# A hybrid delta-rule layer on eight cores: early blocks' projections done among the prefix blocks, stored and loaded back

## The chip, the cores and the metric

One Trainium2 chip, all 8 cores. Each core runs the same program on its own half sequence: core 2b on the first half of batch entry b, core 2b+1 on the second. The metric is the device time in microseconds of the slowest core; lower is better.

## The reference, cut to what matters

```python
h = adaln(x, g_norm_mix, shift_m, scale_m)
p = h @ w_in                       # 1024 -> 3592: gate_b, gate_c, h_conv, q, k, v, z, a, bt
ya = gate_b * causal_depthwise_conv(gate_c * h_conv, conv_w_mix)      # then a norm over groups of 64
qkv = silu(causal_depthwise_conv(concat([q, k, v]), conv_w_qkv))
q = l2_normalize(heads(q)); k = l2_normalize(heads(k))                # 4 heads of 128
beta = sigmoid(bt); g_dec = -exp(a_log) * softplus(a + dt_bias)
o = chunked_gated_delta_rule(q, k, v, g_dec, beta)                    # a state runs through the sequence
yb = rms_norm(o, g_dn_out) * silu(z)
x = x + gate_m * (concat([ya, yb]) @ w_out)
h = adaln(x, g_norm_ffn, shift_f, scale_f)
gt, up = split(h @ w_gate_up)                                         # hidden 2816
x = x + gate_f * ((silu(gt) * up) @ w_down)
return adaln(x, g_norm_final, shift_o, scale_o)
```

Batch 4, sequence 8192, width 1024. Only the delta rule's state couples distant tokens; everything else needs the few tokens just before.

## The kernel before, in words

A block is 512 tokens (4 tiles or chunks of 128). A core runs 16 blocks: 0 to 7 are the prefix, the half sequence ahead of its own (masked out on cores that hold a first half), for which only the state is worked out; 8 to 15 are its own, with output.

What a block does, by step name:
- `norm` (ACT Square with a sum, L1617), `norm_x` (ACT scaling, L1623), `norm_T` (PE transposes, L565; ACT L1636 and DVE L1248 write h1T, or h2T for the second norm).
- `proj` (L576: K, V, and Q for own blocks, 8 matmuls of 512 columns per head), `ab`, `conv_k` (L617, by diagonal weights), `conv_v` (L628), `ksq` (ACT square of k and q, L1666), `sumsq`, `k_tok` (transposes of k), `scal0` to `scal3` (small vectors of the decays, with ACT's Exp and Ln).
- `rows`, `decay`, `attn`: the decayed products of k with k and of q with k, with Exp on ACT (L1709, L1717, L1721).
- The chunk chain: `lane` (DVE solves 16 x 16 triangles in a layout reached through DRAM: M out, lane_M in, lane_dr out, T in), `base`, three `merge` levels, then the state: `st_p`, `st_v`, `st_s`, `st_o`, `o_x`. Chunk c+1 runs three slots behind chunk c.
- Own blocks alone: `z_gate`, `proj_h`, `proj_c`, `conv_m`, `gate_b`, `gate_y` (the mix branch; L576, L582, L789), `o_T` (L811), `out_proj` (L822), the second norm, the feed-forward `ffn_g` and `ffn_u` (L576 with `arena,ring`), `ffn_down` (L851), `final`.

Every engine has one in-order program, written by walking one list of steps; the generator `order` makes that list with `weave`, which mixes several lists evenly. For prefix block b it weaves its projections with the end of block b-1's chunk chain. Conditioning jobs (`ada`, 16 of them, L555), casts of the weights to bf16 in DRAM (48, on POOL's queue) and folds of gates into w_out and w_down (30) are strewn among the prefix blocks. Block 8 has a stage of its own. From block 9 on there is one iteration per block b, with p = b-1:

```python
yield from ld + weave(proj_kv(b) if p > nblk_pre else [], [("o_T", p, c) for c in range(NT)] + late)
yield from op[:2] + [n2[0], op[2], n2[1], n2[4], op[3], n2[2], n2[5], n2[3], n2[6]]
...
yield from weave(rest[:2] + [n2[7]] + rest[2:4] + n2T, prep[:at])
yield from weave(rest[4:13], prep[at:])
yield from weave(rest[13:], dec)
yield from norm_later(weave(ffn_steps(p), sum(chunk_steps(b, 3), []), [("gap",)] * 2 + nxt_n + [("gap",)] + nxt_T + [("gap",)] * 4))
```

So block b's projections and mix branch lie between block p's output transposes, output projection and second norm, and block b's chunk chain lies in block p's feed-forward. Block 15 has nothing beside its own output stages.

SP issues nearly all transfers, in order, with its waits in between: x tiles, the weights of a ring of four 1 MB slots (each load waits for the last use of its slot, up to four ahead), the M and lane transfers, and the output. The residual's x tiles (`x_load` with f = 1) stand behind the third output store of the block before. In the prefix slots 0 and 1 hold the K and V weights, and slots 2 and 3 are the conditioning jobs' staging. PSUM has two pools of four banks taken in turn: "d" for projections and feed-forward, "n" for convolutions and the chain.

## Time and profile before

| | us |
|---|---|
| median of 3 runs | 2705.52 |
| lowest and highest | 2696.85, 2964.52 |
| span of the profiled execution, slowest core | 2695.0 |
| spans of the eight cores | 2666.7 to 2695.0 |

The profiled execution's own time isn't listed apart from these runs; its span lies 1.85 us under the lowest of them, and that difference is taken for what lies around it. The profile page has the busy time of the engines over the whole span, and the span in 40 slices. Since the program has three sorts of stretch (prefix blocks, block 8, iterations), the windows and the order in time are of more use than the page's totals. A matmul's span covers its whole way through the array, so spans of neighbours overlap.

### The profile page before, as it was taken

How to read it: one execution, taken by the hardware profiler on the slowest of the kernel's cores; microseconds unless marked ns; L12 is line 12 of the kernel's file. 1: busy time of each engine (PE TensorE's matmuls, PEld its weight loads, DVE VectorE, ACT ScalarE, POOL GpSimd, SP SyncE). 2: the span in 40 equal slices, each digit the busy share in tenths (PEclk: the TensorE clock that was granted, in tenths of full speed). 3: DMA queues.
4: the chain of work that ended last, by engine and by line, in shares of the span. 5: the costliest groups of instructions: out<-in, count | busy, mean ns of one | idle time of the engine just before them, and what ended most of it. 6: DMA issues, size and time to landing. Idle time of an engine off the chain costs nothing.

```text
span 2695.0 us, 49166 instructions; the slowest of 8 cores (2666.7 to 2695.0 us)
## 1 busy us (share of the span) xinstructions
PE 2347.2 (87%) x15796; PEld 1281.9 (48%) x16040; DVE 1323.5 (49%) x2785; ACT 981.4 (36%) x1661; POOL 284.8 (11%) x573
## 2 busy tenths in 40 slices
PE   4778877767786899999999999999999999999898
PEld 2434544445554454454545445454544545454443
DVE  1236656566567445534634553563455356345512
ACT  1433454434543442352244225224422522441221
POOL 2200011000001110111011010101101010110100
PEclk9888888978797999999999999999999999999999
DMA  8844577555423326444463544446354444625434
GB/s 196 179 113 138 140 185 191 133 131 142 128 84 88 110 83 187 147 137 142 126 189 89 183 138 143 142 126 189 87 176 143 147 142 126 197 80 154 164 115 132
DMA packets 361171, 380.29 MB, mean 141 GB/s; under 512 B 80944, under 2 KB 314672, under 8 KB 360928
## 3 DMA queue, kind: packets, MB, share of 16 engines
q1 hardware_dynamic: 350688, 355.78, 43.1%
q0 software_dynamic: 10240, 21.35, 6.0%
q8 instruction: 142, 2.33, 0.4%
q14 instruction: 101, 0.83, 0.1%
HBM read 364.35 MB, written 52.95 MB: 155 GB/s over the span
## 4 chain that ended last, share of the span: by engine, by line
PE 59%; DMA 12%; DVE 10%; issue 8%; SPq 5%; ACT 4%; POOL 1%; DVEq 1%; ACTq 0%; POOLq 0%
PE ps L576 24%; PE ps L851 9%; PE ps L582 4%; PE ps L822 4%; SPq L971 3%; DMA ring<-wout_bf 3%; PE ps L555 3%; PE ps L617 2%; DMA arena<-w_down 1%; PE ps L708 1%; DMA arena<-b_bc 1%; PE ps L565 1%; DMA ring<-w_ada 1%; DMA arena<-lane_dr 1%; PE ps L628 1%
## 5 line engine op out<-in xcount | busy, mean ns | idle before, releaser
L576 PE MATMUL ps<-arena,ring 128*128 128x512 bf16 x2746 | 625.1, 380 | 5.4 <-DVE arena L1248 1.5
L576 PE MATMUL ps<-h1T,ring 128*128 128x512 bf16 (+1 forms) x1817 | 417.4, 378 | 21.6 <-DVE h1T L1248 10.5
L576 PEld LDWEIGHTS ps<-arena,ring 128*128 128x128 bf16 x2816 | 269.7, 98 | 302.0 <-issue 3.9
L851 PE MATMUL ps<-ring,arena 128*128 128x512 bf16 x1363 | 327.8, 384 | 2.1
L576 PEld LDWEIGHTS ps<-h1T,ring 128*128 128x128 bf16 x1888 | 179.4, 100 | 208.0 <-issue 32.1
L1787 ACT ACTIVATE arena<-ps 128x512 f32<-128x512 f32 x176 | 104.3, 597 | 431.5 <-PE ps L576 431.4
L1565 DVE TENSOR_TENSOR arena<-ps,arena 128x512 bf16<-128x512 f32 x176 | 121.3, 689 | 227.0 <-PE ps L576 212.1
L851 PEld LDWEIGHTS ps<-ring,arena 128*128 128x128 bf16 x1408 | 133.5, 99 | 139.3 <-issue 8.1
L1449 DVE TENSOR_TENSOR arena<-ps,cmb 128x512 bf16<-128x512 f32 x192 | 131.4, 686 | 94.7 <-PE ps L708 93.4
L1026 POOL TENSOR_TENSOR st<-st,prm 128x1 f32<-128x1 f32 (+2 forms) x192 | 163.7, 853 | 28.7 <-POOL st L1080 0.8
L555 PE MATMUL ps<-ring,arena 128*128 128x512 f32 x224 | 106.3, 630 | 39.4 <-DMA ring<-w_ada 39.3
L708 PE MATMUL ps<-arena 128*128 128x128 bf16 x768 | 83.2, 237 | 59.3 <-DMA arena<-lane_dr 44.6
L1647 ACT ACTIVATE arena<-ps 128x512 bf16<-128x512 f32 (+1 forms) x82 | 48.1, 586 | 223.8 <-PE ps L576 223.8
L1260 DVE CAST arena<-ps 128x512 bf16<-128x512 f32 (+1 forms) x82 | 55.4, 676 | 149.5 <-PE ps L576 149.1
L822 PE MATMUL ps<-ring,arena 128*128 128x512 bf16 x496 | 111.7, 379 | 11.8 <-DMA ring<-wout_bf 5.4
L582 PE MATMUL ps<-ring,h1T 128*128 128x512 bf16 x487 | 115.9, 379 | 2.1 <-issue 0.7
L708 PEld LDWEIGHTS ps<-arena 128*128 128x128 bf16 x768 | 63.3, 107 | 105.4 <-issue 80.8
L1080 POOL TENSOR_SCALAR st<-st 128x1 f32<-128x1 f32 x96 | 20.9, 218 | 863.2 <-ACT xsb L1617 862.4
L1738 ACT ACTIVATE arena<-arena 128x512 bf16<-128x512 f32 x64 | 40.3, 629 | 181.1 <-DVE arena L1497 181.1
L617 PE MATMUL ps<-arena,diagq 128*128 128x512 bf16 x367 | 100.1, 398 | 5.1 <-issue 2.1
L726 PE MATMUL ps<-arena 128*128 128x128 bf16 x768 | 80.4, 232 | 18.1 <-DVE arena L1484 10.5
L1617 ACT ACTIVATE xsb<-xin 128x1024 bf16<-128x1024 f32 x64 | 67.2, 1050 | 65.8 <-DMA xin<-x_pre 57.5
(203 smaller groups left out, 3424.5 us busy)
## 6 DMA issues: line engine op xcount, KB each, us to landing
ring<-wgu_bf SPq DMA_DIRECT2D x80, 1024.0 KB, 6.8
ring<-win_bf SPq DMA_DIRECT2D x59, 1024.0 KB, 7.1
ring<-wdn_bf SPq DMA_DIRECT2D x32, 1024.0 KB, 6.7
xin<-x_own SPq DMA_DIRECT2D x48, 512.0 KB, 6.3
ring<-w_ada SPq DMA_DIRECT2D x10, 2048.0 KB, 10.5
xin<-x_pre SPq DMA_DIRECT2D x32, 512.0 KB, 6.2
ring<-wout_bf SPq DMA_DIRECT2D x16, 1024.0 KB, 14.7
out<-arena SPq DMA_DIRECT2D x32, 512.0 KB, 3.4
```

The source lines that it names most:

```text
L555: mm = pe.matmul(t[:], lhsT=crep[:, kc, :], rhs=src[:, kc, :], start=(kc == 0), stop=(kc == 7))
L576: mm = pe.matmul(t[:, 0:n], lhsT=wt[:, kc, j * P:(j + 1) * P], rhs=hT[:, kc, c0:TB], start=(kc == 0), stop=(kc == 7))
L582: mm = pe.matmul(t[:], lhsT=h1T[:, kc, c * P:(c + 1) * P], rhs=wt[:, kc, :], start=(kc == 0), stop=(kc == 7))
L617: mm = pe.matmul(bank[:], lhsT=diagq[:, cc, tap, :], rhs=qkvp[:, cc, 5 + tap:5 + tap + TB], start=(tap == 0), stop=(tap == 3))
L708: mm = pe.matmul(hs(t, h), lhsT=c4(M[set_of(b)], c)[:, h, :], rhs=c4(T, c)[:, h, :], start=not add, stop=not add or h == 3)
L822: mm = pe.matmul(t[:], lhsT=mixT[:, kc, tt * P:(tt + 1) * P], rhs=rtile(("o", b, hf))[:, kc, :], start=(kc == 0), stop=(kc == 7))
L851: mm = pe.matmul(psk(("fd", b, hf, tt))[:], lhsT=actT[:, J, tt * P:(tt + 1) * P], rhs=rtile(("d", b, hf, G))[:, j, :], start=(J == 0), sto ...
L971: sp.dma_start(out=T[16 * k:16 * k + 16, :, :].rearrange("p a (b c) -> p (a b) c", b=4)[:, :, 16 * k:16 * k + 16], in_=bass.AP(lane_dr.ten ...
L1026: pool.tensor_tensor(out=ap, in0=ap, in1=bass.AP(half.tensor, half.offset, [list(half.ap[0]), [0, n]]), op=ALU.pow).then_inc(*done)
L1449: dve.tensor_tensor(out=c4(W, c), in0=ps3(("y", b, c, lvl)), in1=bch(cmb[:, lvl - 4, :]), op=ALU.mult).then_inc(*W_dve.tick(b, c, lvl))
L1565: dve.tensor_tensor(out=actT[:, J, :], in0=psk(("fu", b, J))[:], in1=sl[:, J % 2, :], op=ALU.mult).then_inc(*fa_dve.tick(b, J))
L1787: act.activation(out=sl[:, J % 2, :], in_=psk(("fg", b, J))[:], func=AF.Silu).then_inc(*fs_act.tick(b, J))
```

## The change

- Blocks 8 to 12 (`early`, NE = 5) get their state-free part ahead of time. For blocks 8, 9, 10 (NEP = 3) it is woven into prefix blocks 5, 6, 7 (`e = E0 + b - nad`), for block 11 into block 8's preparation, for block 12 into block 8's chunk chain. It is the first norm, all seven projections, all convolutions, the mix branch and silu(z); a/b projections are kept in SBUF (`abE`).
- The results (q, k, v, yn, zs: 20 pieces of 128 x 512 bf16 per block) are written to staging tiles, five for blocks 8 to 10 and eight for 11 and 12, stored to DRAM by SP (`e_store`, two steps late) and loaded back in five transfers of 512 KB at the start of the block's iteration (`e_load`).
- Weights of early projections use ring slots 2 and 3 alone, two ahead, since slots 0 and 1 hold K and V. The conditioning jobs, which stage there, end with prefix block 4 (`nad` = 5, it was 6). 24 casts lie in blocks 0 to 4 and 24 in 5 to 8.
- The halo of block 8 (last tokens of the prefix) no longer comes from block 7's projections of 128 columns, which go away; `hx_*` steps norm the last tile of the prefix once more and project four tokens (160 matmuls of 4 columns).
- In the iterations of blocks 9 to 12 the projections, convolutions and mix branch are gone; squares of k and q, k transposes and scalars stand among output projection and second norm, and `rows`, `decay`, `attn` go into the feed-forward's weave.

The core of the diff (waits, events and the forms of the engines' step functions for loaded blocks are left out; the program's print above has the functions before):

```diff
+    NE = 5
+    NEP = 3
+    E0, E1 = nblk_pre, nblk_pre + NE
+    EL = E1 - 1
...
-        nad = min(nblk_pre - 1, 6)
-        ncb = nblk_pre - 1
+        nad = nblk_pre - NEP
...
+            slot = 2 + turns[0] % 2 if early(key[1]) and key[0] in ("pj", "z", "h", "c", "b") else turns[1] % NSLOT
...
+        def early_front(e):
+
+            def pj(t):
+                return ([("hx_proj", t)] if e == E0 else []) + [("halo_in", e, t)] + [("proj", e, t, h) for h in range(4)] + [("halo_out", e, t)]
+
+            z = [("z_gate", e, c) for c in range(NT)]
+            one = pj(0) + z[:2] + [("conv_k", e, 0, h) for h in range(4)] + pj(1) + z[2:]
+            one += [("conv_k", e, 1, h) for h in range(4)] + pj(2) + [("ab", e)] + [("conv_v", e, c) for c in range(NT)]
+            two = [("hx_proj", 3), ("hx_proj", 4)] if e == E0 else []
+            for j in range(4):
+                two += [("proj_h", e, j), ("proj_c", e, j)]
+            two += [("u_in", e), ("u_halo", e), ("conv_m", e, 0), ("conv_m", e, 1)]
+            for c in range(NT):
+                two += [("gate_b", e, c)] + ([("conv_m", e, c + 1)] if 1 <= c < 3 else []) + ([("gate_y", e, c - 1)] if c else [])
+            return with_stores(one), with_stores(two + [("gate_y", e, 3)])
...
+                    A = weave(proj_kv(b), extra[:n], casts[:2], lanes, tail, early_norm(e))
+                    A += [("norm_T", e, 0, kp) for kp in range(4)]
+                    A += weave(one, prep[:at], extra[n:], casts[2:4], body[:k])
+                    A += weave(two, prep[at:] + dec, casts[4:], body[k:], [("gap",)] + nxt_n) + nxt_T
...
+            yield from weave(tail + [("e_load", b, 0), ("e_load", b, 2), ("e_load", b, 1)], lanes, early_norm(E0 + NEP), casts[:1])
+            yield from [("norm_T", E0 + NEP, 0, kp) for kp in range(4)]
+            yield from weave(one, body, casts[1:])
+            yield from weave(two, prep + dec, end, [("e_load", b, 3), ("e_load", b, 4)] + early_norm(EL))
+            yield from [("norm_T", EL, 0, kp) for kp in range(4)]
+            lanes, late = chunk_steps(b, 3)
+            one, two = early_front(EL)
+            yield from norm_later(weave(one + two, lanes + late))
...
+                if early(b):
+                    yield from ld[:2] + weave([("e_load", b, 0), ("e_load", b, 2), ("e_load", b, 1)], [("o_T", p, c) for c in range(NT)] + late)
+                    yield from ld[2:] + [("e_load", b, 3), ("e_load", b, 4)]
+                    yield from weave(ops + [n2[7]] + n2T, prep)
...
+                delta = (dec if early(b) else []) + sum(chunk_steps(b, 3), [])
+                yield from norm_later(weave(ffn_steps(p), delta, [("gap",)] * 2 + nxt_n + [("gap",)] + nxt_T + [("gap",)] * 4))
```

What it does to PE's order in prefix block 6. Before, behind the a/b projection (L603; L617 is the k convolution, the rest the merges of block 5):

```order
L603 MATMUL ps<-wab,h1T 128x8 x32
L766 MATMUL ps<-arena 128x128 x4
L617 MATMUL ps<-arena,diagq 128x512 x4
L705 MATMUL ps<-identb 128x512
L708 MATMUL ps<-arena 128x128 x4
L617 MATMUL ps<-arena,diagq 128x512 x4
L719 MATMUL ps<-arena 128x128 x4
L726 MATMUL ps<-arena 128x128 x4
L705 MATMUL ps<-identb 128x512
L708 MATMUL ps<-arena 128x128 x4
```

After, at the same place (L719 and L724 are the early block's q projection and z, L787 its q convolution or block 6's k convolution, L878 to L899 the merges):

```order
L709 MATMUL ps<-identb,xsb 128x128 x32
L719 MATMUL ps<-h1T,ring 128x512 x24
L878 MATMUL ps<-identb 128x512
L881 MATMUL ps<-arena 128x128 x4
L719 MATMUL ps<-h1T,ring 128x512 x8
L787 MATMUL ps<-arena,diagq 128x512 x4
L892 MATMUL ps<-arena 128x128 x4
L899 MATMUL ps<-arena 128x128 x4
L724 MATMUL ps<-ring,h1T 128x512 x16
L787 MATMUL ps<-arena,diagq 128x512 x4
L878 MATMUL ps<-identb 128x512
```

Projections in groups of 8 to 24 matmuls of 512 columns now stand between the merge steps.

PE at the output projection of block 9, before (L822; L617 the convolutions of block 10, L582 its z, L565 the transposes of the second norm):

```order
L822 MATMUL ps<-ring,arena 128x512 x64
L617 MATMUL ps<-arena,diagq 128x512 x4
L582 MATMUL ps<-ring,h1T 128x512 x8
L617 MATMUL ps<-arena,diagq 128x512 x4
L582 MATMUL ps<-ring,h1T 128x512 x8
L617 MATMUL ps<-arena,diagq 128x512 x8
L582 MATMUL ps<-ring,h1T 128x512 x8
L617 MATMUL ps<-arena,diagq 128x512 x8
L582 MATMUL ps<-ring,h1T 128x512 x8
L617 MATMUL ps<-arena,diagq 128x512 x4
L565 MATMUL ps<-identb,xsb 128x128 x8
```

After (L995; L816 to L838 are sums, transposes and small vectors of block 10, L709 the transposes of the second norm, L719 the feed-forward, L845 a decay):

```order
L995 MATMUL ps<-ring,arena 128x512 x64
L816 MATMUL ps<-onesb,arena 128x1 x32
L824 MATMUL ps<-identb,arena 128x128 x4
L831 MATMUL ps<-sc,cst 128x16
L832 MATMUL ps<-sc,cst 128x16
L824 MATMUL ps<-identb,arena 128x128 x8
L709 MATMUL ps<-identb,xsb 128x128 x16
L824 MATMUL ps<-identb,arena 128x128 x4
L709 MATMUL ps<-identb,xsb 128x128 x16
L838 MATMUL ps<-identb,split 48x128 x3
L719 MATMUL ps<-arena,ring 128x512 x8
L845 MATMUL ps<-cmb,identb 128x512
```

The convolutions and projections that stood between output projection and feed-forward are gone, and the first decay step stands behind the feed-forward's first group.

ACT at the same place, before (L1617 Square of the second norm, L1623 its scaling, L1652 the convolution's silu):

```order
L1617 ACTIVATE xsb,st<-arena 128x1024 x2
L1623 ACTIVATE xsb<-arena,st 128x1024
L1617 ACTIVATE xsb,st<-arena 128x1024
L1623 ACTIVATE xsb<-arena,st 128x1024
L1617 ACTIVATE xsb,st<-arena 128x1024
L1623 ACTIVATE xsb<-arena,st 128x1024
L1652 ACTIVATE arena<-ps 128x512
```

After (L1956 to L1960 are `scal0`, L1939 squares of k and q, L1876 Square and L1893 scaling of the second norm, L1966 Ln, L1949 copies of k):

```order
L1956 ACTIVATE sc<-sc 128x32
L1958 ACTIVATE sc<-sc 128x32
L1960 ACTIVATE sc<-sc 128x32
L1939 ACTIVATE arena<-arena 128x512 x2
L1876 ACTIVATE xsb,st<-arena 128x1024
L1939 ACTIVATE arena<-arena 128x512 x3
L1876 ACTIVATE xsb,st<-arena 128x1024
L1939 ACTIVATE arena<-arena 128x512 x2
L1893 ACTIVATE xsb<-arena,st 128x1024
L1939 ACTIVATE arena<-arena 128x512
L1966 ACTIVATE sc<-ps 128x16
L1949 ACTIVATE arena<-ps 128x512
```

Eight squares of loaded k and q, which wait for the loads, now stand in ACT's order among the norm's instructions.

## Rows read from the trace of the kernel before

**Rows 1.** Page, first line and part 1: busy us (share) xinstructions.
```profile
span 2695.0 us, 49166 instructions; the slowest of 8 cores (2666.7 to 2695.0 us)
...
PE 2347.2 (87%) x15796; PEld 1281.9 (48%) x16040; DVE 1323.5 (49%) x2785; ACT 981.4 (36%) x1661; POOL 284.8 (11%) x573
```

**Rows 2.** Page, part 2: granted TensorE clock, tenths, 40 slices.
```profile
PEclk9888888978797999999999999999999999999999
```

**Rows 3.** Windows: us, busy of each engine (x), clock, DMA share, GB/s.
```profile
core 0: us, PE busy (x) PEld busy (x) DVE busy (x) ACT busy (x) POOL busy (x), PEclk, DMA share, GB/s
0.00:478.00 478.00, 349.26 (x2444) 205.50 (x2464) 218.72 (x528) 183.91 (x315) 64.22 (x156) 0.88 0.69 164
478.00:728.00 250.00, 182.64 (x1566) 118.57 (x1574) 154.61 (x368) 110.30 (x196) 19.95 (x43) 0.81 0.51 133
728.00:825.00 97.00, 83.62 (x707) 49.95 (x717) 58.94 (x145) 42.18 (x77) 0.22 (x1) 0.96 0.27 77
825.00:913.00 88.00, 59.35 (x464) 38.42 (x469) 63.30 (x142) 28.44 (x45) 17.76 (x31) 0.81 0.35 109
913.00:1833.00 920.00, 869.06 (x5661) 456.89 (x5764) 444.45 (x880) 337.70 (x565) 97.31 (x184) 0.99 0.46 138
```

**Rows 4.** PE in time, prefix block 6: start, us, line, xcount [idle <-releaser].
```profile
568.89 2.75 PE L576 MATMUL ps<-h1T,ring 128*128 128x512 bf16 x7 [3.46 <-DVE h1T L1248]
...
592.53 1.03 PE L603 MATMUL ps<-wab,h1T 128*128 128x8 bf16 x32
...
598.79 0.38 PE L708 MATMUL ps<-arena 128*128 128x128 bf16 x4 [2.87 <-DMA arena<-lane_dr]
...
610.81 1.95 PE L628 MATMUL ps<-diagq,arena 128*128 128x128 bf16 x32
...
612.59 0.39 PE L740 MATMUL ps<-arena 128*128 128x128 bf16 x4
...
647.43 2.78 PE L576 MATMUL ps<-h1T,ring 128*128 128x512 bf16 x7 [3.46 <-DVE h1T L1248]
```

**Rows 5.** PE in time, output projection of block 9 to that of 10.
```profile
1148.94 1.89 PE L822 MATMUL ps<-ring,arena 128*128 128x512 bf16 x8
...
1224.37 20.88 PE L576 MATMUL ps<-arena,ring 128*128 128x512 bf16 x94
...
1361.41 1.89 PE L576 MATMUL ps<-h1T,ring 128*128 128x512 bf16 x8
...
1385.89 1.89 PE L822 MATMUL ps<-ring,arena 128*128 128x512 bf16 x8 [0.23 <-DMA ring<-wout_bf]
```

**Rows 6.** PE from the last output transposes on, and DVE's residual row.
```profile
2535.29 1.50 PE L811 MATMUL ps<-identb,arena 128*128 128x128 bf16 x24
...
2540.95 6.96 PE L822 MATMUL ps<-ring,arena 128*128 128x512 bf16 x31 [2.41 <-ACT arena L1777]
2551.07 7.07 PE L822 MATMUL ps<-ring,arena 128*128 128x512 bf16 x31 [3.15 <-DVE arena L1559]
2564.59 3.57 PE L565 MATMUL ps<-identb,xsb 128*128 128x128 bf16 x32 [6.45 <-ACT xsb L1623]
...
2571.74 75.66 PE L576 MATMUL ps<-arena,ring 128*128 128x512 bf16 x341 [0.22 <-issue]
2647.24 38.15 PE L851 MATMUL ps<-ring,arena 128*128 128x512 bf16 x172
...
2550.24 1.29 DVE L1559 TENSOR_TENSOR arena<-ps,xin 128x512 f32<-128x512 f32 x2 [6.08 <-DMA xin<-x_own]
```

**Rows 7.** ACT groups by form: xcount | busy us, mean ns | idle.
```profile
L1666 ACT ACTIVATE arena<-arena 128x512 bf16<-128x512 bf16 x96 | 59.0, 636 | 0.0
...
L1691 ACT ACT_TABLE_LOAD x8 | 10.3, 1283 | 2.5 <-PE ps L643 2.4
```

**Rows 8.** DMA issues: xcount, KB each, median us to landing.
```profile
ring<-win_bf SPq DMA_DIRECT2D x59, 1024.0 KB, 7.1
...
ring<-wout_bf SPq DMA_DIRECT2D x16, 1024.0 KB, 14.7
```

551 lines of the change are left out of this document (377 added, 174 removed).

## The prediction

> **What bounds the kernel now.** I read the page's first part first: the matmuls' spans fill 87% of the span, DVE 49%, ACT 36% [rows 1]. Then the granted clock: 0.7 to 0.9 in the first third, 1.0 behind it [rows 2]. Then busy time by stretch, cut at the places where a block's projections or its output projection begin [rows 3]; then PE in order of time in one prefix block, in one whole iteration and at the end of the kernel [rows 4 to 6].
>
> Busy time flatters PE, since the spans of pipelined matmuls overlap, so I count what the array needs. At full clock the 176 matmuls of the last half of the last feed-forward take 38.15 us, 0.217 us for 512 columns [rows 6]; 32 matmuls of 128 columns take 612.59 - 610.81 = 1.78 us, 0.056 us each [rows 4]. With these two prices on every matmul that the program issues, the stretch 478 to 728 (prefix blocks 5 to 7) needs 46.9 + 40.1 + 45.2 = 132 us of its 250; 728 to 825 (block 8 up to its lane solve) needs 77 of 97; 825 to 913 (block 8's chunk chain) 44 of 88; and the four iterations from 913 to 1833 need 839 of 920. Inside an iteration the feed-forward (1224.37 to 1361.41) needs 128.0 of 137.0 [rows 5]. So PE binds behind 913 and idles in front of it: there the chain of small merges, lane round trip and state steps sets the pace, with waits of 2.87 us for the lane load and 3.46 us for h1T [rows 4], and the idle array also falls to 1.2 GHz (0.81 granted in 478 to 728) [rows 3].
>
> (The Trainium skill, Perfetto Trace Analysis, Identifying the Most-Contended Engine, calls matmul occupancy a poor measure of the distance to the roofline. By occupancy the 250 us of the three blocks had 27% free, 67 us, by columns 47%, 118 us. The change brings 222 us into the whole front: by the first figure nearly all of it would lengthen the front and the sum would be some 45 us higher, by the second it is the sum below.)
>
> **What is moved.** One early block holds 256 matmuls of 512 columns (seven projection groups and the q and k convolutions), 144 of 128 columns (v and mix convolutions, transposes) and the a/b projection (0.9 us): 55.5 + 8.0 + 0.9 = 64.4 us. For block 8 it stays in the front. For blocks 9 to 12 it leaves the iterations. The work isn't removed, so the gain is only what idle time it fills. Counted stretch by stretch, the program after needs 107.8, 103.2 and 102.6 us in prefix blocks 5 to 7, 92.8 for block 8's part, 68.2 for its chain (which now has block 12 woven in), and 609 in the four iterations: 151.5 each, and 3.4 more in the last, which prepares block 13.
>
> **Term 1, the first 478 us: +6 (0 to +10).** The 12 later conditioning jobs are spread over five blocks, not six, so one job of 6.9 us comes in. Ten fewer casts run there; I give them nothing.
>
> **Term 2, prefix blocks 5 to 7: +132 (+118 to +169).** Each has three parts. (a) K and V projections, the lane solve and now the early block's norm: before, 568.89 to 592.53 plus the a/b matmuls, 26 us [rows 4]; the norm has its loads, four Squares and four scalings in the same time, so 26 again. (b) The early block's transposes stand unwoven, and its first projection waits for h1T as a block's first does now: 3.5 us [rows 4]. (c) The rest needs 89.0, 84.9 and 87.2 us in dense groups of eight. How well is it filled? Below by 728 to 825 (77 of 97, 0.79), above by the feed-forward (128 of 137, 0.93) [rows 3, 5]. I take 0.89, nearer the feed-forward, because two matmuls in three are of its kind; DVE's load per time is alike (77 of 137 there, some 72 of 127 here) and ACT's about 75 of 127. In this 0.89 stand the loads that now come late: only two ring slots serve the early weights, so the c weights are asked for behind the last v store and land 7.1 us later [rows 8], with about 3.6 us of matmuls between, and b's are asked for when h's slot is free, with about 5: some 5 + 2 us a block. Sum: 129.5 + 124.9 + 127.5 = 382 against 250. Ends: 368 and 419. The removed 128-column projections of block 7 and the added halo projections (160 matmuls of 4 columns) are in the counts. The 100 stores of 128 KB go through five and eight staging tiles, one per 5 us or so, each like a matrix store; I cost them at nothing, hidden by the distance of two stores.
>
> **Term 3, block 8: +25 (+20 to +37) and +2 (-3 to +12).** First part: 26.5 us of norm and lanes over little matmul work, then 84.9 / 0.89 = 95.4: 122 against 97. Second part: the same chain took 88 us with PE at 44 and DVE busy 63.3 [rows 3]. 24 us of matmuls more fit into its idle time: 90.
>
> **Term 4, four iterations: -178 (-130 to -205).** Feed-forward: 132.3 us of matmuls now, since the decays are woven in; the 9 us of loss stay and DVE gets its decay products, so 144 (141 to 152). Ahead of it the projections covered the output transposes, the residual's load and the second norm. That cover goes. The last block shows the place without cover: transposes at 2535.29, output projection at 2540.95 with 3.15 us in its middle for the residual's load (DVE sees xin land at 2550.24), 6.45 us for xsb, first full-clock feed-forward matmul at 2571.74: 36.4 us for some 19 of work [rows 6]. SP asks for that load in the same place as there, behind the third output store. New here: ACT has eight squares of k and q of 0.636 us in its order ahead of most of the norm [rows 7], with Ln, Exp and four k transposes' copies, while two of the norm's scalings come earlier: 5.1 + 3 - 3 gives 41.5 (33 to 52). Queued behind a late k load on ACT are these squares, then the norm, then PE. One iteration: 41.5 + 144 = 185.5, four 742, against 920. The other queue moved past is SP's: five loads of 512 KB stand around the residual's, its first tiles still ahead.
>
> A rule against this part: the Trainium skill (ScalarE: Activation LUTs, What ACT_TABLE_LOAD costs and Rules for kernel authors) says to group calls by table set, a switch costing 1283 ns and a drain about as long again. The change puts Exp between Silus. The trace has the load at the same 1283 ns [rows 7]; the drain no row here isolates. By the order a feed-forward gets some 7 switches for 1. By the load alone that is 6 x 1.28 = 7.7 us of ACT in 144, hidden; with the page's drain 16 us, and the term might be some 5 us an iteration worse. The sum doesn't use it.
>
> **The sum.** 6 + 132 + 25 + 2 - 178 = -13 us against the profiled execution's span of 2695.0. Its own time is taken as the run of 2696.85, 1.85 us more; the median of the runs shown is 2705.5. On that median: 2692.
>
> **Rivals.**
> A, the front fills like a feed-forward. For it: the early work depends on nothing in the chain, and clock returns when PE doesn't idle. Against it: three bunches per block without cover. With 0.93, a first part of 24 us, chain unchanged and 182 us an iteration: 0 + 112 + 18 - 2 - 192 = -64, so 2641.
> B, late weights, slower. Place: c and b loads of each of five early blocks, on two ring slots. If the front's casts, folds, stores and norms slow them to the 14.7 us that the wout loads take now [rows 8], c waits 12 and b 10 us, 15 more than in the sum, times five = 75, and PE cools down in each, some 10 more: +72, 2777. Each us of landing costs ten, so it turns the sum to slower from 7.1 + 13 / 10 = 8.4 us, and passes 2% near 13. Against: other loads of these weights land in 7.1. The rule that all queues run on the same 16 engines and interleave (the Trainium skill, DMA: Bandwidth & Descriptors, Issuing engines are not separate DMA queues) would favour B; in 478 to 728 the DMA share is 0.51 [rows 3].
> C, the cover missed behind the output projection costs more than it gave: 52 + 152 = 204 an iteration, term 4 is -104: +61, 2766.
> D, the change doesn't fill anything: if early blocks add their full matmul time and the waits stay, the front grows by 222 and the gain is 178: +50, 2755.
>
> **Chances.** Sum and its surroundings 0.46, A 0.32, B 0.08, C 0.06, D 0.08. About 2% (54 us) can be told from no change. The ends of the terms add to -70 and +98, and all at one end is unlikely; 8 in 10 is 2630 to 2765. Faster by over 2% comes from A and the sum's lower side: 0.36; within 2%: 0.45; slower: 0.19.
>
> **What would show it.** Right: output projections of blocks 8 and 9 start near 1080 and 1265, about 185 us apart, against 233 now; from output transposes to feed-forward about 41 us with the longest PE wait on xsb or xin; granted clock over 0.95 in the middle of prefix blocks 5 to 7, each near 127 us; PE waits on win_bf of 3 to 5 us once or twice a block. Wrong: block 8's output projection before 1040 (A), waits on win_bf over 8 us (B), a gap over 50 us ahead of the feed-forward (C), prefix blocks over 140 us (D).

## The result and the profile after

The changed kernel takes 2848.78 us (median of 6 runs) against 2710.95 us of the kernel before in the same comparison: a ratio of 1.053, with a 95% interval of 1.048 to 1.057. It is slower by 5.3%, and the time lies above the predicted range of 2630 to 2765. Some runs were disturbed by a lower clock on one die: ratios and profiled executions leave them out, the two medians here don't, and e3, e4 and e6 below have one undisturbed run each and so no ratio.

The cores' spans and clocks of the kernel after:

```profile
core 0: 2813.5 us, clock 0.924
...
core 5: 2845.5 us, clock 0.916
...
die 0 (median of its cores): 2824.2 us, clock 0.921
die 1 (median of its cores): 2829.2 us, clock 0.920
```

The page's first part and the granted clock, to be held against [rows 1, 2]:

```profile
PE 2415.8 (85%) x16112; PEld 1301.6 (46%) x16112; DVE 1324.0 (47%) x2791; ACT 1018.4 (36%) x1682; POOL 287.0 (10%) x594
...
PEclk9777998897989798969989999999999999999999
```

Core 0 grew by 118.5 us (2695.0 to 2813.5), the mean over the cores by 147, and the slowest core by 150.5 (to 2845.5 on core 5). The page's shares show no new bottleneck engine: DVE and ACT stay under 50%. The clock digits are restless up to the 21st of the 40 slices, at about 1490 us. Where the time went is seen in the stretches of core 0, cut at the same places of the program as [rows 3]. After the whole prefix up to block 5 come blocks 5, 6 and 7, block 8 in two pieces, its chain up to the first out-projection, and the four shortened iterations:

```profile
core 0: us, PE busy (x) PEld busy (x) DVE busy (x) ACT busy (x) POOL busy (x), PEclk, DMA share, GB/s
0.00:481.00 481.00, 361.27 (x2493) 206.88 (x2493) 221.01 (x535) 184.39 (x316) 57.95 (x143) 0.90 0.58 154
481.00:652.00 171.00, 128.28 (x1086) 76.28 (x1086) 70.22 (x156) 69.46 (x117) 20.23 (x43) 0.85 0.49 128
652.00:802.00 150.00, 121.46 (x918) 70.55 (x918) 67.39 (x147) 67.34 (x114) 19.69 (x40) 0.87 0.50 134
802.00:946.00 144.00, 117.85 (x911) 68.77 (x911) 68.80 (x150) 56.85 (x99) 15.54 (x30) 0.90 0.46 123
946.00:971.00 25.00, 4.26 (x36) 3.57 (x37) 11.26 (x35) 11.35 (x16) 5.19 (x11) 0.50 0.53 126
971.00:1089.00 118.00, 100.00 (x796) 58.44 (x795) 56.57 (x125) 56.14 (x99) 15.16 (x28) 0.90 0.44 127
1089.00:1208.00 119.00, 87.98 (x657) 50.45 (x655) 65.07 (x144) 31.46 (x52) 15.52 (x27) 0.87 0.23 72
1208.00:1951.00 743.00, 659.78 (x4150) 340.83 (x4149) 379.08 (x780) 260.79 (x406) 53.36 (x113) 0.94 0.46 146
```

The four iterations take 743 us where 742 were predicted, against 920 before, and the first 481 us are 3 longer. So the loss is all in the front: 481 to 1208 is 727 us, against 435 (478 to 913) before and 594 predicted. Its PE busy time is 560 us against 326. PE's idle time there grew as well, from 109 to 167 us. What PE waited for in the front (total us, number of waits, longest), in the kernel after (L709 the transposes of a norm, L744 those of hx, L719 projections, L758 those of hx, L838 small vectors, L881 a merge, L913 a state step, L984 output transposes, L995 the output projection):

```profile
PE ps L709 <- ACT xsb L1893: 33.9, 7, 9.2
PE ps L913 <- ACT arena L2015: 23.5, 5, 12.2
PE ps L719 <- DMA ring<-win_bf: 19.3, 4, 6.2
PE ps L995 <- DMA ring<-wout_bf: 11.7, 1, 11.7
PE ps L719 <- DVE h1T L1475: 10.8, 7, 3.2
PE ps L758 <- DMA ring<-win_bf: 10.6, 2, 6.5
PE ps L838 <- DVE scx L1606: 10.1, 4, 2.9
PE ps L984 <- DVE arena L1772: 8.0, 1, 8.0
PE ps L881 <- DMA arena<-lane_dr: 7.9, 1, 7.9
PE ps L744 <- ACT xsb L1887: 7.4, 1, 7.4
```

and in the kernel before (478 to 913; L708 to L726 merges, L576 projections, L740 a state step):

```profile
PE ps L708 <- DMA arena<-lane_dr: 23.1, 4, 11.1
PE ps L719 <- DVE arena L1449: 12.3, 11, 3.4
PE ps L726 <- DVE arena L1484: 10.5, 1, 10.5
PE ps L576 <- DVE h1T L1248: 8.9, 3, 3.5
PE ps L740 <- ACT arena L1738: 8.7, 3, 4.2
...
PE ps L576 <- DMA ring<-win_bf: 1.2, 1, 1.2
```

The early work did cover old holes: lane_dr fell from 23.1 to 7.9, and the waits for the chain's merges (L1449) are gone from the head of the list. But it brought waits of its own: the norm (xsb, 33.9 + 7.4), its weights (19.3 + 10.6), the output weights (11.7, which end the front and fall just behind 1208) and the state copy (L2015, 23.5 against 8.7).

### The profile page after: what moved, and what is told of

It reads as the page before. It is cut to its first block, busy times and chain, and to the rows that moved or that the text cites. A ratio compares the mean times of both kernels' runs of the same rounds, so it can differ in the third digit from the quotient of the medians.

```text
span 2845.5 us, 50011 instructions; the slowest of 8 cores (2813.5 to 2845.5 us)
## 1 busy us (share of the span) xinstructions
PE 2415.8 (85%) x16112; PEld 1301.6 (46%) x16112; DVE 1324.0 (47%) x2791; ACT 1018.4 (36%) x1682; POOL 287.0 (10%) x594
## 4 chain that ended last, share of the span: by engine, by line
PE 66%; DMA 9%; DVE 8%; issue 7%; ACT 5%; SPq 2%; POOL 1%; DVEq 0%; ACTq 0%; POOLq 0%
PE ps L719 31%; PE ps L1024 8%; PE ps L724 4%; PE ps L699 3%; PE ps L787 3%; PE ps L995 2%; PE ps L709 2%; PE ps L801 2%; DMA ring<-win_bf 2%; DMA arena<-w_ada 1%; ACT xsb L1893 1%; PE ps L881 1%; PE ps L899 1%; POOL st L1233 1%; DMA xin<-x_own 1%
## 5 line engine op out<-in xcount | busy, mean ns | idle before, releaser
L719 PE MATMUL ps<-arena,ring 128*128 128x512 bf16 x2816 | 638.5, 383 | 6.1 <-DVE arena L1475 6.1
L719 PE MATMUL ps<-h1T,ring 128*128 128x512 bf16 x1792 | 439.3, 399 | 37.9 <-DMA ring<-win_bf 20.6
L719 PEld LDWEIGHTS ps<-arena,ring 128*128 128x128 bf16 x2816 | 271.4, 98 | 312.5 <-issue 16.7
L1024 PE MATMUL ps<-ring,arena 128*128 128x512 bf16 x1408 | 330.5, 384 | 0.0
L719 PEld LDWEIGHTS ps<-h1T,ring 128*128 128x128 bf16 x1792 | 176.5, 102 | 245.4 <-issue 90.3
L2068 ACT ACTIVATE arena<-ps 128x512 f32<-128x512 f32 x176 | 104.7, 597 | 412.3 <-PE ps L719 412.1
L1024 PEld LDWEIGHTS ps<-ring,arena 128*128 128x128 bf16 x1408 | 133.7, 99 | 140.8 <-issue 7.4
L995 PE MATMUL ps<-ring,arena 128*128 128x512 bf16 x512 | 122.1, 400 | 28.9 <-DMA ring<-wout_bf 21.5
L1917 ACT ACTIVATE arena<-ps 128x512 bf16<-128x512 f32 x80 | 47.5, 594 | 234.4 <-PE ps L719 234.2
L724 PE MATMUL ps<-ring,h1T 128*128 128x512 bf16 x512 | 128.4, 399 | 2.7 <-DMA ring<-win_bf 2.6
L709 PE MATMUL ps<-identb,xsb 128*128 128x128 bf16 x768 | 75.2, 271 | 65.2 <-ACT xsb L1893 60.8
L1487 DVE CAST arena<-ps 128x512 bf16<-128x512 f32 x80 | 54.9, 686 | 157.7 <-PE ps L719 157.4
L881 PE MATMUL ps<-arena 128*128 128x128 bf16 x768 | 79.8, 230 | 30.2 <-DMA arena<-lane_dr 20.6
L2015 ACT ACTIVATE arena<-arena 128x512 bf16<-128x512 f32 x64 | 40.3, 629 | 179.2 <-DVE arena L1754 179.1
L709 PEld LDWEIGHTS ps<-identb,xsb 128*128 128x128 bf16 x768 | 66.6, 125 | 73.9 <-issue 70.3
L787 PE MATMUL ps<-arena,diagq 128*128 128x512 bf16 x384 | 98.5, 391 | 2.3 <-ACT arena L1925 1.3
L995 PEld LDWEIGHTS ps<-ring,arena 128*128 128x128 bf16 x512 | 51.3, 102 | 97.7 <-issue 45.1
```

The lines of the kernel that those rows point to most:

```text
L709: mm = pe.transpose(out=pbk(("xT", b, f, kp))[:, k2 * 512 + tt * P:k2 * 512 + (tt + 1) * P], in_=xsb[:, tt, kc * P:(kc + 1) * P], identity ...
L719: mm = pe.matmul(t[:], lhsT=wt[:, kc, j * P:(j + 1) * P], rhs=hT[:, kc, :], start=(kc == 0), stop=(kc == 7))
L724: mm = pe.matmul(t[:], lhsT=h1T[:, kc, c * P:(c + 1) * P], rhs=wt[:, kc, :], start=(kc == 0), stop=(kc == 7))
L787: mm = pe.matmul(bank[:], lhsT=diagq[:, cc, tap, :], rhs=qkvp[:, row, 5 + tap:5 + tap + TB], start=(tap == 0), stop=(tap == 3))
L881: mm = pe.matmul(hs(t, h), lhsT=c4(M[set_of(b)], c)[:, h, :], rhs=c4(T, c)[:, h, :], start=not add, stop=not add or h == 3)
L995: mm = pe.matmul(t[:], lhsT=mixT[:, kc, tt * P:(tt + 1) * P], rhs=rtile(("o", b, hf))[:, kc, :], start=(kc == 0), stop=(kc == 7))
```

## Experiments

Fourteen kernels were run. One measure serves all of them, worked out from each profile and averaged over its eight cores: F, from the first transpose of prefix block 5's norm to the first out-projection matmul (block 8), and how much of F PE was busy; the start of that out-projection; and the start of out-projection 13, behind which all kernels but e8 run alike. Each row is one execution. The start of F, ahead of which all kernels with five early blocks run the same order, lies between 474 and 484 us in them, so a difference of up to some 10 us at an out-projection says little by itself.

```
kernel        F    busy  idle  outproj 8  outproj 13
before        448  343   105    912        2084
after         740  571   169   1222        2230
e1_weights    706  564   143   1183        2184
e2_convs      735  569   165   1212        2220
e3_nohx       722  567   155   1200        2208
e4_decout     741  575   166   1217        2248
e5_ne3        618  464   154   1070        2174
e6_actst      723  567   156   1200        2201
e7_nonorm     693  552   141   1170        2180
e8_before_dec 446  341   104    911        2125
e9_combo      698  557   140   1172        2165
e10_half      620  451   169   1096        2088
e11_combo3    595  460   135   1045        2138
e12_ahead     686  561   125   1165        2161
e13_ahead3    591  462   129   1049        2143
e14_fill      705  586   119   1190        2184
```

From one out-projection to the next, blocks 8 to 12, the kernel after needs 197, 187, 184 and 206 us against 234 to 235 before (the last one holds block 13's projections).

**e1, weights asked for earlier.**

```diff
-            for j in range(4):
-                two += [("proj_h", e, j), ("proj_c", e, j)]
+            for x, j in (("h", 0), ("c", 0), ("h", 1), ("c", 1), ("h", 2), ("h", 3), ("c", 2), ("c", 3)):
+                two += [("proj_" + x, e, j)]
...
+                if h == 0 and t == 2 and early(b):
+                    weights(("h", b), 2)
...
+                if b == E0 + 1 and i == 0:
+                    weights(("o", E0, 0), 2)
```

> Edit: the c weights of an early block are asked for three projections earlier, the b weights two projections earlier (h 2 and h 3 moved ahead of c 2), and block 8's output weights at the start of its out-projection part instead of behind it. Nothing is left out. On core 0 of the changed kernel PE waits 29.9 us for win_bf between 480 and 1240 us and 11.7 us for wout_bf before the first out-projection. Theory (the front's time is matmul time plus the waits of each bunch, one after the other, with nothing else to hide them): nearly all of it comes off, win_bf waits under 8 us in sum and wout_bf under 2 us, the time falls by 30 to 42 us, to 2807 to 2819, a ratio of 1.036 to 1.041 to the kernel before. Rival (the delta chain and the evictions set the pace, and PE would wait for them anyway): the waits go over to the xsb, state-copy or eviction rows, and the time falls by less than 12 us, ratio above 1.048.

The ratio is 1.040 (1.031 to 1.048), and the profiled run took 2796.82 us, 50 less than the kernel after's 2846.5. The waits on core 0 went as the theory said, from 29.9 to 1.5 us and from 11.7 to 3.6:

```profile
PE ps L995 <- DMA ring<-wout_bf: 3.6, 1, 3.6
...
PE ps L758 <- DMA ring<-win_bf: 1.5, 1, 1.5
```

F fell by 34 us, and 11 us more came off the first iteration (197 to 186), which had held the second half of the wait for the output weights. Waits taken off came off the time.

**e2, convolutions ahead of the early transposes.**

```diff
-                    A += [("norm_T", e, 0, kp) for kp in range(4)]
-                    A += weave(one, prep[:at], extra[n:], casts[2:4], body[:k])
+                    A += prep[:at - 3] + [("norm_T", e, 0, 0), ("norm_T", e, 0, 1), prep[at - 3], ("norm_T", e, 0, 2),
+                                          prep[at - 2], ("norm_T", e, 0, 3), prep[at - 1]]
+                    A += weave(one, extra[n:], casts[2:4], body[:k])
```

> Edit: in prefix blocks 5 to 7 the prefix block's own k and v convolutions (8 groups of 16 matmuls, about 7 us) are taken out of the dense second stage and put between the early block's norm and its transposes, some of them between the transposes. Nothing is left out. Theory (PE stands idle there because the norm of the early block, x load, square, root, scale, has nothing beside it): the waits for xsb and h1T in these three blocks shrink by about the 7 us of work in each, the time falls by 15 to 22 us, ratio 1.045 to 1.048. Rival (the convolutions are missed as cover in the second stage, or their evictions hold up ScalarE's norm): nothing is won, within 5 us of 2849, ratio 1.051 to 1.055.

The ratio is 1.051 (1.048 to 1.054), at the rival's edge, and F fell by 5 us, which the measure can't tell from no change. The xsb wait fell as meant, and another took its place: PE waits for the k convolutions' evictions, which stand behind the norm in ACT's order (the longest such wait, 7.97 us, ends at 528.84, right behind the norm's last scaling at 524.68 to 525.81).

```profile
PE ps L710 <- ACT xsb L1894: 13.8, 4, 6.7
PE ps L802 <- ACT arena L1926: 13.2, 4, 8.0
```

**e3, no hx part, and e7, no norms either.** Both leave work out, as their expectations say. e3 cuts the hx steps from the order:

```diff
-            return ([("hx_load",), ("gap",), ("hx_norm",), ("hx_x",), ("hx_T",)] if e == E0 else []) + n
+            return [] + n
...
-            two = [("hx_proj", 3), ("hx_proj", 4)] if e == E0 else []
+            two = []
```

and e7 the early norms on top of that:

```diff
-            n = norm_steps(e, 0)[0]
+            n = []
...
-                    A += [("norm_T", e, 0, kp) for kp in range(4)]
```

> Left out: the recomputation of the three tokens ahead of block 8 (hx: an x load, norm, 8 transposes, 160 small matmul groups on 4 columns), so that the convolutions of block 8 start on zeros. Core 0: prefix block 5 takes 171 us against 150 and 144 for blocks 6 and 7. Theory (this once-only part is a bunch of its own with waits of 7.4 us for its xsb and small matmuls with nothing beside them): front shorter by 12 to 22 us, all of it in prefix block 5; time down by as much. Rival (block 5 is longer for another reason, its weight loads or the late ada and fold work): less than 6 us.

> Left out: in all five early blocks the x loads, norms and transposes, so that their projections read the h1T of the prefix block before them, and the hx part as well. Matmuls of projections, convolutions, gates, all stores and loads stay. Away with it go 5 x 64 transposes (18 us at 0.056) and the waits for xsb and h1T of the early blocks. Of the front, first out-projection at 1222 us (mean of the cores) against 912 before. Theory (each early block is a bunch of its own: norm, x loads, transposes with nothing beside them, then projections; this is the largest part of what the front lost beyond matmul time): with the hx part 60 to 90 us come off, first out-projection at 1130 to 1160. Rival (clock and the delta chain's waits: PE would lose the same elsewhere): only the transposes and hx come off, 25 to 40 us, at 1180 to 1200.

The hx part is worth 18 us of F, 22 at the first out-projection, all of it in prefix block 5: the theory. PE's waits for the weights don't go with it. The kernel after has 29.9 us of them, 10.6 at the hx matmuls (L758); without hx other projections meet the same late weights:

```profile
PE ps L719 <- DMA ring<-win_bf: 31.7, 6, 7.3
```

The five norms with transposes are worth 29 us more, of which the transposes are 18 us of work; together 52 us at the out-projection, between the two forecasts for e7. The norm bunches are a part of the loss, not its largest. In e7 the wait for win_bf grew to 33.7 us, since the q weights, asked for at the norm's transposes in the kernel after, are asked for later there: the experiment undersells the norms by a few us.

**e4, decays out of the feed-forward part.**

```diff
-                    yield from weave(ops + [n2[7]] + n2T, prep)
+                    yield from weave(ops + [n2[7]] + n2T, prep + dec)
...
-                delta = (dec if early(b) else []) + sum(chunk_steps(b, 3), [])
+                delta = sum(chunk_steps(b, 3), [])
```

> Edit: in the four iterations of blocks 9 to 12 the decays of the loaded block (rows, decay, attn, lane_in) are woven behind the preparation beside the output projection, as the kernel before has them ahead of the feed-forward part, and not between its matmuls. Nothing is left out. Theory (between the feed-forward matmuls they cost little): each iteration gets longer by 3 to 8 us, since PE waits there for the exponentials; the time rises by 10 to 30 us, ratio 1.057 to 1.064, and the table loads of ScalarE in the feed-forward part fall. Rival (the woven decays and their table switches slow the feed-forward part, a part of what the change lost): the time falls by 10 us or more, ratio under 1.049.

Its profiled run took 2863.68 us (2846.5 in the kernel after's). The steps between out-projections are 202, 191, 192 and 214: 4, 4, 8 and 8 longer. The woven decays are a gain, with their table loads: without them 12 fewer stand ahead of the feed-forward's Silu (L2068), and the iterations are longer all the same:

```profile
L2068 ACT ACT_TABLE_LOAD x7 | 9.0, 1283 | 33.9 <-PE ps L719 24.9 <-DVE arena L1805 9.1
```

against 19 in the kernel after.

```profile
L2068 ACT ACT_TABLE_LOAD x19 | 24.4, 1283 | 55.1 <-PE ps L719 46.1 <-DVE arena L1805 9.1
```

**e5, three early blocks.**

```diff
-    NE = 5
-    NEP = 3
+    NE = 3
+    NEP = 1
```

> Edit: three early blocks (8, 9, 10) instead of five, one of them in the prefix loop (beside block 7) instead of three. Nothing is left out. On core 0 an early block adds 61 to 88 us to its prefix block (171, 150 and 144 us against 83.3) and takes about 50 us off an iteration (186 against 236). Theory (an early block's work costs in the front its whole matmul time and its own waits): two blocks fewer save 2 x 64 and cost 2 x 50, the time falls by 20 to 45 us, to 2804 to 2829, ratio 1.034 to 1.044. Rival 1 (a fixed cost of the first early block, its halo part and the stores' start, makes the loss, and further blocks are nearly free of it): the time stays or rises, ratio 1.050 to 1.06. Rival 2 (the loss is spread evenly with no fixed part, and goes down in proportion to the blocks): 143 x 3/5 = 86 us above the kernel before, ratio 1.032.

Ratio 1.033 (1.030 to 1.037), just at the edge between the theory's 1.034 and rival 2's 1.032, which the run doesn't separate; rival 1 is out in its strong form. The two blocks less give 122 us of F, 61 each (76 each at the out-projection, since the first 478 us get shorter too), and lengthen the way from out-projection 8 to 13 from 1008 to 1104 us, 48 each. But a fixed part there is. Block 8 takes nothing out of an iteration, so five early blocks move four and three move two. At out-projection 13 four moved blocks stand 146 us behind the kernel before and two stand 90: 28 us a moved block, and by extension some 34 us for what is paid once. That extension is an estimate; no run has block 8 alone as its early block.

**e6, stores issued by ScalarE.**

```diff
             def e_store(e, i):
+                return
...
+            def e_store(e, i):
+                act.wait_ge(*(yn_dve.at(e, i - 12) if 12 <= i < 16 else z_act.at(e, i - 16) if i >= 16 else v_act.at(e, i - 8) if i >= 8 else
+                              ck_act.at(e, 1 - i // 4, i % 4)))
+                r, k, _ = stg_of(e, i)
+                act.dma_start(out=E_dr[e - E0][:, i * TB:(i + 1) * TB], in_=stg(e, i)).then_inc(*stg_out[r][k].dma(e, i))
```

> Edit: the 100 stores of the early blocks are issued by ScalarE, behind the evictions that fill them, and not by SyncE. Nothing is left out. On SyncE they stand ahead of x loads and weight loads in the front; it waited 10 to 25 us in a first stage for events of other engines. Theory (SyncE's order does not set the end, x loads wait for their two buffers and weights for their slots): within 8 us of the changed kernel either way. Rival (the stores hold up the x loads and weights behind them): the time falls by 15 us or more, win_bf and xsb waits of PE fall.

The rival holds: the profiled run took 2817.57 us, F fell by 17 us, and 9 us came off the first iteration. The cause is queueing on SP: in the front of the kernel after, SP stood 42.5 + 39.3 + 31.3 + 26.4 = 139.5 us at the stores' waits (L1157) with the loads behind them. PE's waits for xsb fell by 2.5 us on core 0, those for win_bf by about half:

```profile
PE ps L719 <- DMA ring<-win_bf: 8.9, 2, 4.9
...
PE ps L758 <- DMA ring<-win_bf: 6.7, 1, 6.7
```

**e8, the kernel before with its decays in the feed-forward part.**

```diff
-                yield from weave(rest[13:], dec)
-                yield from norm_later(weave(ffn_steps(p), sum(chunk_steps(b, 3), []),
+                yield from rest[13:]
+                yield from norm_later(weave(ffn_steps(p), dec + sum(chunk_steps(b, 3), []),
```

> Edit to the kernel before: the decays of blocks 9 to 15 are woven between the feed-forward matmuls, ahead of the delta chain, and not with the last gate steps ahead of them; no early blocks. Nothing is left out. Theory (from the run with the decays out of the feed-forward part, where each iteration of the changed kernel got 4 to 8 us longer): seven iterations shorter by 3 to 6 us each, time 2655 to 2680 against 2698, ratio 0.984 to 0.993. Rival (here the last gate steps, and not the feed-forward part, had room for them, and the chain starts later): same or slower, ratio 0.998 to 1.015.

The rival holds, and more: 1.021 (1.012 to 1.031), 243 us an iteration against 234. Its new PE waits sum to 9 us; in one iteration, L672 is the transposition of the decays' rows, for which the last gate steps were the cover:

```profile
PE ps L672 <- DVE rowsT L1355: 5.4, 1, 5.4
...
PE ps L697 <- ACT arena L1709: 1.9, 1, 1.9
PE ps L680 <- ACT arena L1717: 1.8, 1, 1.8
```

So the same move helped in the shortened iterations and harmed in the full ones. That the gate steps' cover makes the difference is argued from these waits, not tried alone.

**e9, e1 + e2 + e6 together; e10, the same with half of the early projections.** e10's edit: in `project` and `project_tok` of blocks 8 to 12 `range(8)` becomes `range(4)`.

```diff
-                project(bank, wt, h, h1T).then_inc(*pj_mm.tick(b, t, h))
+                project(bank, wt, h, h1T, 4 if early(b) else 8).then_inc(*pj_mm.tick(b, t, h))
```

> Edit: the three edits together, weights asked for earlier, convolutions between the early norm and its transposes, stores issued by ScalarE. Nothing is left out. Alone they moved the first out-projection (mean of the cores, 1222 us in the changed kernel) to 1183, 1212 and 1200. Theory (the waits stand one after the other, and weights and stores share part of theirs): 1222 - 39 - 10 - 8 to -15, so 1158 to 1165, time 2765 to 2785, ratio 1.024 to 1.032. Rival (what one edit frees, the next releaser takes): no better than the first alone, 1178 or later, ratio 1.037 or more.

> The combined kernel, with half of the early blocks' projection matmuls left out (4 of the 8 of each group, in q, k, v, h, c, b and z of blocks 8 to 12; 112 matmuls of 512 columns a block). At 0.217 us that is 24.3 us a block, 121.5 us for five, all in the front; loads, norms, evictions, stores and the iterations behind are as they were. Theory (the early matmuls fill no hole: what the front got longer by is their own time): the first out-projection comes 110 to 145 us earlier than in the combined kernel (part of it was run at 1.2 GHz). Rival (the front is paced by evictions, the delta chain or loads, and matmul time was hidden by them): under 75 us earlier.

e9: 1.032 (1.030 to 1.035), out-projection 8 at 1172. The three edits gave 39, 10 and 22 us alone and 50 together, 7 to 14 short of the expectation and ahead of the rival. e10: the first out-projection comes 76 us earlier, right at the rival's bound of 75 and far from the theory's 110. Of 121.5 us of matmul work 63% was on the path; PE was busy 106 us less and idle 29 more. Core 0, first e9, then e10 (stretch, its length, PE busy and its instructions, clock, DMA share, GB/s):

```profile
473.00:1170.00 697.00, 561.97 (x4512) 0.88 0.47 131
```

```profile
473.00:1080.00 607.00, 442.98 (x3951) 0.85 0.56 150
```

So early matmuls did fill something, about a third of their time, and the strict form of the theory (they hide nothing) fell.

**e11, e9 with three early blocks.** 

> The combined kernel with three early blocks instead of five. Nothing is left out. Two blocks fewer took 59 us off the mean span of the changed kernel; with 6 to 10 us of waits a block already gone, an early block costs about 66 us in the front and gives back 49. Theory: 25 to 40 us faster than the combined kernel, ratio 1.010 to 1.022, still slower than before. Rival (without its avoidable waits an early block pays for itself, so five are as good as three): within 8 us of the combined kernel.

1.018 (1.015 to 1.021), 27 us less at out-projection 13 and 38 in the median time, as expected. With the avoidable waits gone, two blocks less take 102 us from F, 51 each (63 each at the out-projection), and add 49 each behind it.

**e12 and e13, block 11's norm ahead of its stage; e14, matmuls in the holes.** e12 is e9 and

```diff
+                    if b == LP:
+                        nxt_n = early_norm(e + 1)
...
-            yield from weave(tail + [("e_load", b, 0), ("e_load", b, 2), ("e_load", b, 1)], lanes, early_norm(E0 + NEP), casts[:1])
...
-            yield from weave(one, body, casts[1:])
+            m = len(one) // 3
+            yield from weave(one[:m], tail + [("e_load", b, 0), ("e_load", b, 2), ("e_load", b, 1)], lanes, casts[:1])
+            yield from weave(one[m:], body, casts[1:])
```

e13 is that with `NE = 3`, `NEP = 1`, and e14 is e12 and, ahead of the wait for xsb,

```diff
+                    if f == 0 and early(b):
+                        for kc in range(NFILL):
+                            pe.matmul(t[:], lhsT=ring[0][:, kc % 8, 0:P], rhs=ring[0][:, kc % 8, :], start=True, stop=True)
```

> The combined kernel with one more edit: the norm of early block 11 (x loads, squares, scaling) is woven into the last stage of prefix block 7, where no other norm runs, and the stage of its own that it had behind block 7 (946 to 971 on core 0 of the changed kernel: 25 us with 4.3 us of TensorE busy) is gone, its transposes and projections following at once, woven with the lane steps. Nothing is left out. Theory (a bunch with nothing beside it costs its whole length): the first out-projection comes 20 to 32 us earlier than in the combined kernel, at 1140 to 1152, ratio 1.021 to 1.025. Rival (the stage is as long as it is because of the delta chain of block 7, lanes and tail, and not of the norm): under 10 us.

> The same edit with three early blocks instead of five. Nothing is left out. Two blocks fewer took 27 us off at the start of out-projection 13 in the combined kernel (2165 to 2138). Theory: again 20 to 35 us below the five-block kernel of this batch, ratio 1.008 to 1.014, above the kernel before. Rival (with the bunches covered the five-block kernel catches up): within 10 us of it.

> The kernel of this batch with five early blocks, plus 24 matmuls of 512 columns on data at hand, whose result nobody reads, ahead of the transposes of each early block, where TensorE waits for xsb: 5.2 us at 0.217, twice that at the lower clock. Theory A (the stretches at the lower clock behind such a wait are a part of the loss that TensorE's own idling makes): TensorE's mean clock in the front rises and the first out-projection comes no later or up to 10 us earlier, although 26 to 52 us of work were added. Theory B (the clock comes back by itself soon, and matmuls in the hole only push the rest back where the wait was shorter): 10 to 30 us later.

e12: the out-projection comes 7 us earlier, F is 12 shorter, ratio 1.032 (1.025 to 1.038): the rival's side, and little beyond what the measure can tell. The 25 us with 4.3 us of PE work were the tail of block 7's chain as much as the norm; in e9 PE waits there for the state copy, 11.17 us, before it waits 6.67 for xsb:

```profile
922.98 0.59 PE L914 MATMUL ps<-arena 128*128 128x128 bf16 x4 [11.17 <-ACT arena L2027]
...
936.81 3.57 PE L710 MATMUL ps<-identb,xsb 128*128 128x128 bf16 x32 [6.67 <-ACT xsb L1905]
```

e13: 1.017 (1.015 to 1.020), 18 us below e12 at out-projection 13, where 20 to 35 were expected and under 10 by the rival: nearer the theory. Its ratio lies above the theory's 1.008 to 1.014, and it is no better than e11.

e14: out-projection 8 at 1190, 25 us later than e12 (5 of them already lost at F's start), with 26 us of matmuls added: theory B. The clock rose on core 0, as A said. Core 0, first e12, then e14:

```profile
472.00:1162.00 690.00, 567.15 (x4456) 0.87 0.48 132
```

```profile
481.00:1184.00 703.00, 579.54 (x4569) 0.90 0.47 130
```

Over all cores it hardly did: from 475 to 1160 e12's eight cores have 0.88 to 0.91, and e14's, cut at the same times, 0.89 to 0.91. So e14 shows that the added work bought no time; it does not show what a clearly higher clock would buy.

Of the kernels that leave no work out none beats the kernel before; e11 and e13 come nearest.

## Why the prediction was wrong

**Term 4, four iterations: right in its sum, in part by luck.** 742 predicted, 743 measured on core 0, with 11.75 us of a wait for wout_bf in it that was not foreseen: the second half of these weights was asked for only at the out-projection. Its two parts erred in opposite ways. From output transposes to the first feed-forward matmul block 9 takes 1434.84 - 1399.53 = 35.3 us, not 41.5; the feed-forward takes 1586.12 - 1434.84 = 151.3, not 144. On the mean of the cores the way from out-projection 8 to 12 got 162 us shorter (936 to 774), on core 0 172 (942 to 770). Of the waits named for the gap, xsb is the longest, at 4.52 us:

```profile
1399.53 1.50 PE L984 MATMUL ps<-identb,arena 128*128 128x128 bf16 x24
...
1412.30 7.07 PE L995 MATMUL ps<-ring,arena 128*128 128x512 bf16 x32 [1.87 <-DVE arena L1816]
...
1421.86 0.56 PE L816 MATMUL ps<-onesb,arena 128*128 128x1 bf16 x16 [2.11 <-ACT arena L1939]
...
1429.38 1.86 PE L709 MATMUL ps<-identb,xsb 128*128 128x128 bf16 x16 [4.52 <-ACT xsb L1893]
...
1434.84 3.57 PE L719 MATMUL ps<-arena,ring 128*128 128x512 bf16 x8 [1.02 <-DVE arena L1475]
```

In the feed-forward PE waited 1.9 and 1.7 us for the decays' exponentials. Whether any of the 7 us is the price of the interleaved table sets, the runs don't isolate; e4 shows only that woven decays cost less than decays in the other place. The Trainium skill (ScalarE: Activation LUTs, Rules for kernel authors) would group the calls by table set. e4 groups them and is slower, e8 ungroups them and is slower too, so grouping decided neither.

**Term 1, the first 478 us: right on core 0,** +3 for +6, too small elsewhere. On the mean of the cores block 5 starts 17 us later (465 to 482), and 9 to 19 later in the other kernels with five early blocks. The kernels with three start it at 450 to 458; that points to the respread conditioning, fold and cast work, which no run moved alone.

**Terms 2 and 3, the front: wrong by 133 us, which on core 0 is the whole error** (727 us against 594; on the mean of the cores terms 1 and 4 add some 11 and 16 us). In the prediction's own measure, matmul columns against time, the front lost 435 - 253 = 182 us before; the sum wanted that loss to shrink to 594 - 475 = 119, and it grew to 727 - 475 = 252. The added work was to fill idle time, and it opened more than it filled. By the parts of the terms:

- (a), the first part of a prefix block, 26 us predicted: 46, 34 and 32 (481 to 527, 652 to 686, 802 to 834). The prediction let the early norm run "in the same time" as the lane solve. It counted the norm's instructions, not that the x loads, squares and root of the early block come after the prefix block's own, through the same two buffers: ScalarE waited 7.7 us for these x tiles in block 5 and 9.6 in block 6, and PE then 9.2 and 4.6 for xsb. Block 5's 12 us more are the hx part, whose matmuls were counted and whose own norm wait (7.4 us) was not; e3 prices the whole at 18 to 22 us. This is 34 us of the error. (The 26 us were also read high: [rows 4] give 593.56 - 568.89 = 24.7.)
- (c), the rest at a fill of 0.89: this is the step that failed most. With (b)'s 3.5 us taken off it took 121.5, 112.5 and 108.5 us for 89.0, 84.9 and 87.2 us of columns: a fill of 0.73, 0.75 and 0.80, below the stated lower end of 0.79 but for block 7. That is 49 us, and in block 8's part (118 us for 84.9, 0.72) 23 us. The 0.89 was set near the fill of the densest stretch of the program, so the new matmuls had to cover most of the chain's waits. e10 shows how little they do: 63% of such matmul time was on the path.
- The late weights inside (c) were sized right: 5 + 2 us a block, 35 in all, against 29.9 waited. They were in the sum; the error is beside them, and what e1 won is no part of it.
- The stores were costed at nothing. e6 shows 17 us spread over the front: not their bytes, but their waits in SP's order, ahead of weight and x loads.
- Block 8's chain, +2: 119 us, +31. DVE was busy 65 us in it, as before, but PE 88 against 59, and a dense group of 512 columns in order ahead of a small merge delays the chain. That last cause was not tried alone. The 8.03 us for the last output transposition stand there; behind it comes the wait for wout_bf, which counts in term 4.

```profile
1207.09 1.01 PE L984 MATMUL ps<-identb,arena 128*128 128x128 bf16 x8 [8.03 <-DVE arena L1772]
1207.89 2.98 PE L995 MATMUL ps<-ring,arena 128*128 128x512 bf16 x8
1222.61 4.00 PE L995 MATMUL ps<-ring,arena 128*128 128x512 bf16 x9 [11.75 <-DMA ring<-wout_bf]
```

**The rivals.** D was nearest, though 70 us short in the front (222 for 727 - 435 = 292): its sign "prefix blocks over 140 us" is what the trace shows in all three (171, 150, 144). e10 corrects its mechanism: the matmuls do hide a third of themselves, and the waits grew instead of staying. B named a true place with a wrong cause. The loads did not slow down, they landed in 6.3 us against 7.1 [rows 8] (in the front alone in 6.0), and no wait for win_bf passed the 8 us of B's sign; they were asked for late, behind stores and for want of a slot, and e1 took 46 us off by asking earlier. A is refuted. C too: the gap is 35 us, not over 50. Of the signs of being right the granted clock failed as well: over 0.95 was named for the middle of prefix blocks 5 to 7, and 686 to 802 had 0.90. The Trainium skill (Perfetto Trace Analysis, Identifying the Most-Contended Engine) calls matmul busy time a poor measure of the distance to the roofline. Of the prediction's two readings the one by busy time still came nearer here: PE's busy time in F grew by 228 us for 222 us of columns, and the front by 292.

```profile
ring<-win_bf SPq DMA_DIRECT2D x46, 1024.0 KB, 6.3
```

**What stays open.** The prediction's counterpart of F is 448 + 159 = 607, with some 28 us of late weights in it (7 in each of four blocks). e9 no longer waits for these weights, so its 698 compare with 579: 119 us over. hx is 18 of them, and the norms 29 - 18 = 11, since their 18 us of transposes were counted. Some 90 us are not assigned. e14 shows that filling PE's waits with matmuls doesn't win them, e12 that one idle stage isn't their place. PE's waits in e9 are many and short: for the state copies (22.5 us in five), for xsb (18.5 in five), for evictions and the chain. That these add up to the 90 is not shown.

## What to carry to other kernels

Moving work from a full stretch to an idle one pays only if it leaves more holes filled than it opens. Here a moved block lengthened F by 61 us, and by 51 with its avoidable waits mended, and gave back 48 to 49 of its 64.4 us of work, since in its old place it had itself been the cover for norm, residual load and transposes. On top came 12 to 15 us a block ahead of F, and the part that is paid once. Take the fill of the receiving stretch from that stretch as it is, with the moved work's own chain (loads, norm, transposes, weights, stores in the queue's order) laid out beside it, and not from the densest stretch of the program. Then ask for weights as early as their slot allows, and keep stores that wait out of the queue that feeds the loads: those two took 46 and 29 us off here.

## What the runs showed of the hardware

Filling PE's waits with 26 us of matmuls made F 19 us longer; the granted clock rose from 0.87 to 0.90 on core 0 and hardly on all cores together (0.88 to 0.91 before, 0.89 to 0.91 after). Halving the early projections lowered it (0.88 to 0.85 on core 0, and on all cores: 0.83 to 0.87 from 475 to 1160, against 0.88 to 0.90), and 121.5 us of work less were only 106 us of busy time less. And 100 stores of 128 KB on SyncE held up the loads behind them by 17 us of the front; issued by ScalarE they cost little there, as PE's wait for its state copies stayed at 23.0 us against 23.5.
